# VectorE scales the former two units' probabilities ahead of the new two units' maxima

**Profiler page.** One profiled execution on the slowest core, in us unless ns is written; L12 is line 12 of the kernel. 1 busy time (PEld: TensorE's weight loads), 2 busy tenths in 40 slices (PEclk: granted clock), 3 DMA queues, 4 the chain that ended last, 5 costly groups with the idle time before them and its releaser, 6 DMA issues. The chain is left out here.

```text
span 1346.6 us, 24488 instructions
## 1 busy us (share of the span) xinstructions
PE 1316.0 (98%) x9852; PEld 1275.4 (95%) x9852; DVE 592.3 (44%) x1038; ACT 488.4 (36%) x860; POOL 37.2 (3%) x60
## 2 busy tenths in 40 slices
PE   6999999999999999999999999999999999999997
PEld 6998999999999999999998976799999999999997
DVE  4756454344444433334654366454344444432221
ACT  6657342222222222224663376433222222221221
POOL 1000000000000000002001000000000000000000
PEclk8999999999999999999999999999999999999999
DMA  6333132222222222233443210032222322222331
GB/s 208 101 106 107 49 91 82 78 78 83 88 78 78 70 75 79 83 99 126 126 112 110 90 61 1 17 92 81 79 78 80 91 78 78 75 69 85 103 93 36
DMA packets 202182, 114.31 MB, mean 85 GB/s; under 512 B 5291, under 2 KB 198475, under 8 KB 202120
## 3 DMA queue, kind: packets, MB, share of 16 engines
q1 hardware_dynamic: 198088, 101.24, 25.8%
q0 software_dynamic: 3840, 12.15, 2.4%
q10 hardware_dynamic: 192, 0.06, 0.0%
HBM read 106.54 MB, written 6.90 MB: 84 GB/s over the span
## 5 line engine op out<-in xcount | busy, mean ns | idle before, releaser
L1091 DVE TENSOR_TENSOR WL<-RAW,WH 128x1024 fp32r<-128x1024 f32 (+3 forms) x209 | 233.8, 1119 | 621.8 <-ACT WH L849 621.7
L849 ACT ACTIVATE WH<-RAW 128x1024 fp32r<-128x1024 f32 (+3 forms) x209 | 203.4, 973 | 519.4 <-PE ACCP L1281 519.4
L1281 PE MATMUL ACCP<-XH,WH 128*128 128x288 f32 x1664 | 360.6, 298 | 5.3 <-DVE XL L1095 5.2
L1281 PE MATMUL ACCP<-XH,WL 128*128 128x288 f32 x1664 | 356.9, 296 | 0.0
L1281 PE MATMUL ACCP<-XL,WH 128*128 128x288 f32 x1664 | 356.7, 296 | 0.0
L1281 PEld LDWEIGHTS ACCP<-XH,WH 128*128 128x128 f32 x1664 | 269.6, 189 | 7.5 <-DVE WL L1091 3.8
L1281 PEld LDWEIGHTS ACCP<-XL,WH 128*128 128x128 f32 x1664 | 268.7, 189 | 0.0
L1281 PEld LDWEIGHTS ACCP<-XH,WL 128*128 128x128 f32 x1664 | 268.6, 189 | 0.0
L1281 PE MATMUL ACCP<-HH,WH 128*128 128x288 f32 (+1 forms) x1104 | 238.0, 297 | 0.0
L1281 PE MATMUL ACCP<-HH,WL 128*128 128x288 f32 (+1 forms) x1104 | 236.5, 296 | 0.0
L1281 PE MATMUL ACCP<-HL,WH 128*128 128x288 f32 (+1 forms) x1104 | 236.4, 296 | 0.0
(11 more groups left out here) (216 smaller groups left out, 969.4 us busy)
## 6 DMA issues: line engine op xcount, KB each, us to landing
RAW<-in_w_gu SPq DMA_DIRECT2D x88, 512.0 KB, 3.7
RAW<-in_w_down SPq DMA_DIRECT2D x32, 384.0 KB, 3.4
RAW<-in_w_down SPq DMA_DIRECT2D x32, 320.0 KB, 3.1
RAW<-in_w_in SPq DMA_DIRECT2D x16, 512.0 KB, 3.6
RAW<-in_w_mem_kv SPq DMA_DIRECT2D x16, 512.0 KB, 3.5
RAW<-in_w_out SPq DMA_DIRECT2D x16, 512.0 KB, 3.6
RAW<-in_w_kv SPq DMA_DIRECT2D x8, 512.0 KB, 3.7
XR<-in_x_prompt SPq DMA_DIRECT2D x4, 512.0 KB, 6.4
```

The lines of the kernel that those rows point to most:

```text
L849: a.activation(WH[:, q % SPLIT_SLOTS, 0:nk, 0:ncol], RAW[:, q % RAW_SLOTS, 0:nk, 0:ncol], ACT.Copy).then_inc(hi_ready, 1)
L1091: v.tensor_tensor(WL[:, q % SPLIT_SLOTS, 0:nk, 0:ncol], RAW[:, q % RAW_SLOTS, 0:nk, 0:ncol], WH[:, q % SPLIT_SLOTS, 0:nk, 0:ncol], ALU.sub ...
L1281: ins_ = t.matmul(ACCP[0:ncol, g % 2, b, 0:c1_ - c0_], w[:, q, k, 0:ncol], m[:, k0 + k, c0_:c1_], start=first and at_ == 0 and n == 0, sto ...
```

**Old kernel.**

- time, median of 3: 1347.68 us (1347.45 to 1349.51)
- the profiled execution: 1348.23 us, span 1346.6 us
- busy: TensorE matmul, VectorE, ScalarE: 98%, 44%, 36% of the span
- granted TensorE clock, mean: 0.995
- attention of layer 0, first maximum to last branch: 115.7 to 140.2 us
- attention of layer 1, first maximum to last branch: 781.0 to 860.1 us

**Reference program.**

```python
def mem_attend(q, k, v):
    s = jnp.einsum('blhd,bmhd->bhlm', q, k).astype(jnp.float32) * MEM_SCALE
    p = jax.nn.softmax(s, axis=-1).astype(v.dtype)
    return jnp.einsum('bhlm,bmhd->blhd', p, v)

def fox_attention(q, k, v, Fq, Fk, q_off):
    ...
        s = jnp.einsum('bqhd,bkhd->bhqk', qb, k).astype(jnp.float32) * FOX_SCALE
        s = s + jnp.swapaxes(fqb, 1, 2)[..., None] - Fk_t
        s = jnp.where(kpos[None, :] <= qpos[:, None], s, -jnp.inf)
        p = jax.nn.softmax(s, axis=-1).astype(v.dtype)
        return jnp.einsum('bhqk,bkhd->bqhd', p, v)
    ...
```

**Modification.** In each turn VectorE's `scale_probs` of two n-1 is moved ahead of `scores` (the maxima) of two n. TensorE and ScalarE have no part in `scale_probs`, so their own orders stay as they are.

```diff
             if closed and closed.last:
                 add("branch_hi", two=closed)
+            if scaled:
+                add("scale_probs", two=scaled)
             if new:
                 add("scores", two=new, m=before["jobs"], s=before["s"], g=before["g"])
             if closed and closed.last:
                 add("branch_lo", two=closed)
-            if scaled:
-                add("scale_probs", two=scaled)
             for e in range(2):
                 if new:
                     add("exp", r=new.rows[e])
```

**After the run.** Run time went up by 1.0%.

The changed kernel took 1363.55 us in the median of six executions (1358.55 to 1364.45), the kernel before 1347.79 us beside it (1347.45 to 1349.51): a ratio of 1.0102, with a 95% interval of 1.0092 to 1.0113. It is slower by 15.8 us. The profiled execution took 1364.45 us.

A forecast was written before the change was run, and what follows sets the result against it. TensorE set the pace before; a serial loop through VectorE and ScalarE would set it after. 7.2 + 2 + 3.7 + 0.9 - 1 = 12.8 us slower: 1360.5 us, between 1356.5 and 1364 us.

The forecast's parts named there:

- serial loop: Attention: scaling of two n-1 waits for both its exponentials, these for their maxima; next maxima wait behind it; 12.8 us slower.
- One remark of the prediction: Attention before the change: VectorE and ScalarE work half a turn apart, so nothing in one turn waits for the other.
- Size of the loop: Mem turns: 1.75 us, about 0.10, 0.19 and 0.62, less overlap, make 2.64 us instead of 2.19, 0.45 more.
- The fox turns: Prompt's 16 fox turns: same loop at four sizes, 11.8 us for four turns instead of 10.85, so 3.7 us more.
- the sample's four: Sample's four fox turns: the same loop costs 0.9 us more.
- sixteen turns at the steady price: Prompt's 16 mem turns: 0.45 us more each, 7.2 us in all.
- the first turns of the two layers: First turns of a layer, where TensorE's queue starts ahead: about 1 us more lost each time, 2 us.
- Draining: End of each layer: TensorE has less left over and the last scaling comes sooner, 0.5 us back per layer.
- The other side: TensorE's transposes no longer wait for scalings, 4.5 us in the second layer; about 1344 us; faster by over 0.2%: 0.04.

**Why the prediction was right, and where its terms were off.**

**The main cause, as forecast.** The changed kernel is 15.8 us slower; 10.4 us of this are a serial loop between VectorE and ScalarE, and most of the rest goes with a lower clock of TensorE in some executions. The prediction said that putting the scaling of the former two ahead of the maxima of the new two ties VectorE and ScalarE into a serial loop: the scaling waits for both exponentials, these wait for their maxima, and the next maxima stand behind the scaling. The trace shows this chain: 2.51 us for a mem turn (one head's attention to the memory tokens, for two units) that took 2.19 us before, when TensorE set the pace. The scores lie ready meanwhile; VectorE takes its instructions in the order given and does not pass the waiting scaling. (The Trainium skill, "TensorE: Matmul & The Clock Gate", section "Architectural detail: the array is 16× 32×32, not 1× 128×128", calls the queues of ScalarE and VectorE strictly first in, first out; the trace agrees: VectorE idles up to 1.24 us on ScalarE before a reciprocal and then runs maxima whose scores had been there.) Two runs settle it. With the old order in the first four turns of each layer and both exponentials ahead of both copies on ScalarE, which takes 0.28 us out of the loop, the kernel took 1348.8 us, a ratio of 1.0004 (0.9994 to 1.0013) to the kernel before. The same order of ScalarE in the kernel before changed nothing (1348.49 us, ratio 1.0000). So the loss is the loop, in the steady turns and in the filling of the pipeline, and not the work. One remark of the prediction was too strong, that nothing in a turn of the kernel before waited for another engine's work of that turn: ScalarE's exponentials waited 25.9 us for the maxima of their own turns there. What was missing was the way back, from ScalarE to VectorE in the same turn.

**Size of the loop: too large.** The forecast was 2.64 us a mem turn and 0.45 us more than before. The stretch from the maxima to the end of the second sum's read was right (1.75 us, 132.72 to 134.47), but the handovers were shorter: the reciprocal started 0.03 us after the read's end instead of 0.10, for which the prediction had no row, and the next maxima 0.54 us after the start of the two scalings instead of 0.6. So 2.51 us, and 0.32 us more a turn instead of 0.45. The fox turns (causal attention) were sized too large too: 11.2 us for four instead of the estimated 11.8, against 10.85 us before. That is 1.4 us in all instead of 3.7 (by its own figures the sum should have had 3.8); the sample's four cost 0.5 us instead of 0.9.

**Where the mem loss sits: misplaced.** The prediction gave 7.2 us to sixteen turns at the steady price and 2 us more to the first turns of the two layers, 9.2 us. The traces give 8.7 us, spread otherwise: the five intervals from the fifth to the tenth maxima of each layer cost 1.6 us, 3.2 us for both layers, and the first four intervals 3.1 us in layer 0 and 2.4 us in layer 1, 5.5 us together, the largest term. (Layer 1 starts at the lower clock in both kernels, so its 2.4 us are no price at full clock.) While the pipeline fills, TensorE has few transposes and values to do yet, and before the change maxima came as little as 1.4 us apart; the loop lets them come every 2.2 us at best. A turn of an idle pipeline loses more than a turn of a full one. With the old order in the first four turns of each layer alone the kernel took 1355.0 us, where the changed kernel measured beside it took 1359.19 us.

**Draining.** The 0.5 us that each layer was to give back at its end did not come: 0.11 and 0.02 us came back.

**The step that was missing: the clock.** The sum of the prediction was 12.8 us and had no term for the clock. The traces of an execution without falls and of the kernel before differ by 10.4 us in the attention and 11.2 us in all. The measured 15.8 us are a median of six executions, and they lie higher because four of these six, and five of all ten of the changed kernel, had a lower mean granted clock (0.988 to 0.990 against 0.993 to 0.995) and took 1362.9 to 1364.5 us against 1358.6 to 1359.4 us. The profile of one of them shows the clock at its lower level of 1.2 GHz inside the attention, for 6.8 us around 126 and as long around 829 us; a profile of the other kind shows none there. These two profiles differ by 1.6 us in the attention of layer 0, 2.0 us in that of layer 1, and 5.0 us over the whole span; 1.4 us of these lie outside the attention. None of the 32 executions of the kernel before came above 1349.92 us. Before the first fall TensorE had idled 0.69 and 0.89 us between the short jobs of the filling, before the second 0.17 and 0.41 us. An execution with the same gaps did not fall, and neither did one whose filling had gaps of 0.69 and 1.34 us (both exponentials ahead of both copies); the kernel before has gaps of 0.66 and 1.41 us in layer 1 at 2.4 GHz. So the length of these gaps does not tell when the clock falls. A third stretch at 1.2 GHz, at the head of layer 1's attention, is no matter of the change alone: it lasts 3.4 us in the kernel before and 6.8 us in the two profiles of the changed kernel. (The Trainium skill, "TensorE: Matmul & The Clock Gate", section "Part 1: The HAM clock gate", names two levels of the clock gate, 1.2 and 2.4 GHz, and says that it goes by how busy TensorE has been recently; the levels agree, as the stretches inside both falls show 0.50 and those around them 1.00.) The changed kernel with some transposes and score matmuls made twice, to fill the gaps of TensorE, held 0.994 to 0.995 in four of four executions, but paid for the work (1361.76 us). This fits the view that idle time of TensorE brings the falls on, and does not prove it; what decides between a fall and none stays open. That the time lay inside the range of 1356.5 to 1364 us was partly luck: a loop that was sized too large and a clock that was left out offset each other. Had the loop cost the full 12.8 us, the executions with falls, some 5 us longer, would by this estimate have come at about 1365 us.

**The other side.** The prediction named as its strongest way to be wrong that TensorE's transposes would no longer wait for scalings, 4.5 us in layer 1. With the old order in the first four turns and both exponentials ahead of both copies, one such wait of 0.2 us is left, and nothing is gained: the transposes of 384 keys that started 2.5 us behind the maxima of 512 keys before (832.58 against 830.11 us) start 2.6 us behind them there (832.64 against 830.05 us), now released by a copy of ScalarE. One wait took the place of the other.

**What to carry to other kernels.**

In a software pipeline over several engines, ask of each engine's order whether an instruction that needs another engine's result of this turn now stands ahead of one that starts the next turn. If it does, the turn becomes the sum of the chain instead of the longest engine's share, and it shows as two engines that wait for each other by turns, each with the other as releaser. Cost the filling by itself: its turns were the fastest here, so they lost the most. Look at the granted clock of several executions too: in half of them it was lower here, for reasons that stay open, and these took some 5 us longer.

**What the runs showed that was not expected.**

- VectorE and ScalarE hand over faster than their durations add up: 0.03 us from the end of a sum's read to the reciprocal, and the next maxima start 0.54 us after the start of two scalings that last 0.62 us.
- The same kernel, at the same instructions, has executions at 1358.6 to 1359.4 us and at 1362.9 to 1364.5 us, five of each; the mean granted clock tells them apart, and in the one profile of each kind that was taken the difference is two stretches of 6.8 us at 1.2 GHz.
- In seven of the eight profiles TensorE's clock is at 1.2 GHz at the head of layer 1's attention, for 3.4 to 6.9 us. The eighth has the same idle times of TensorE there, 2.32 and 0.84 us, and stays at 2.4 GHz.
- Taking the copies out from between the exponentials was worth 5.3 us in one order of VectorE and nothing in the other.
